# A block-causal mask written over the attention scores by VectorE instead of being added by two TensorE products per item

## The diff under test

The tile that held the mask's two operands goes, with the writes that filled it. TensorE issues only the two score products of an item. VectorE, once it has waited for them, writes 1e30 over the masked corner of both banks (64 partitions, 2 x 64 elements), drains, and takes the minimum as before.

```diff
@@ build_trunk @@
-    mask, _ = place("mask", [P, P + 64], BF16, o)
@@ scores(n), TensorE @@
             for m in range(2):
                 r = slice(64 * m, 64 * m + 64)
                 b = score_bank(n) + m
-                pe.matmul(ps[:, b, 0:w], qT[r, pair, i * P:(i + 1) * P], kT[r, pair, 0:w],
-                          start=True, stop=False, skip_group_check=True)
-                mm = pe.matmul(ps[:, b, w - 64:w], mask[r, 0:P], mask[r, P:P + 64],
-                               start=False, stop=True, skip_group_check=True)
+                mm = pe.matmul(ps[:, b, 0:w], qT[r, pair, i * P:(i + 1) * P], kT[r, pair, 0:w], start=True, stop=True)
             mm.then_inc(scores_done, 1)
@@ VectorE, before the heads are normed @@
-        dve.memset(mask[:], 0.0)
-        dve.drain()
-        for r in (0, 64):
-            dve.memset(mask[r:r + 1, 0:64], MASKED)
-            dve.memset(mask[r:r + 1, P:P + 64], 1.0)
@@ least_scores(n), VectorE @@
             dve.wait_ge(scores_done, n + 1)
+            dve.memset(ps[0:64, score_bank(n):score_bank(n) + 2, P * i + 64:P * i + P], MASKED)
+            dve.drain()
             dve.tensor_reduce(soft[:, n % 4, 0:2], ps[:, score_bank(n):score_bank(n) + 2, 0:P * (i + 1)], AX.X, ALU.min
                               ).then_inc(bias_ready, 1)
```

## What the kernel has to compute

```python
for q0 in range(0, s, Q_BLOCK):            # Q_BLOCK = 128, s = 512
    q1 = q0 + Q_BLOCK
    qb, kb, vb = q[:, :, q0:q1], k[:, :, :q1], v[:, :, :q1]
    sc = jnp.einsum("bhqd,bhkd->bhqk", qb, kb).astype(f32) * scale
    qpos = jnp.arange(q0, q1)
    kpos = jnp.arange(q1)
    mask = (kpos[None, :] // CHUNK) <= (qpos[:, None] // CHUNK)     # CHUNK = 64
    p = jax.nn.softmax(jnp.where(mask, sc, -jnp.inf), axis=-1)
    p = p.reshape(b, DIFF_HEADS, 2, Q_BLOCK, q1)
    a = p[:, :, 0] - lam * p[:, :, 1]
    outs.append(jnp.einsum("bhqk,bhkd->bhqd", a.astype(v.dtype), vb))
```

## Baseline

| what | value |
|---|---|
| median of 3 runs | 1933.17 us (1932.73 to 1935.15) |
| the profiled execution | 1933.41 us, span 1931.6 us |
| TensorE (PE) busy, all products | 1904.6 us (99% of the span) |
| VectorE (DVE) busy | 807.6 us (42%) |
| ScalarE (ACT) busy | 720.1 us (37%) |
| mean granted TensorE clock | 0.998 of full speed |
| the mask products (L591) | 64, from 847.0 to 956.0 us into the span, 189 ns median of one |
| the minima (L1733) | 32, from 847.3 to 956.9 us, 816 ns median of one |

### One profiled run, no edit

The page is one execution under the profiler, slowest core; times in us unless marked ns, Lnnn a source line. Parts: engine busy times, 40 slices in busy tenths (PEclk is TensorE's granted clock), DMA queues, the critical chain, the costliest instruction groups (busy, mean ns, idle before and its releaser), DMA issues.

```text
span 1931.6 us, 29393 instructions
## 1 busy us (share of the span) xinstructions
PE 1904.6 (99%) x11982; PEld 1647.8 (85%) x11982; DVE 807.6 (42%) x1237; ACT 720.1 (37%) x1125; POOL 546.0 (28%) x297
## 2 busy tenths in 40 slices
PE   9999999999999999999999999999999999999998
PEld 8888788888888887877669999999999877888887
DVE  6365552200000007856742110110101676899997
ACT  5332232332222215366630000000010565878785
POOL 4457664365445544442121002000010100200010
PEclk9999999999999999999999999999999999999999
DMA  9523223233333332320009999788887787999993
GB/s 350 183 77 92 72 96 101 77 109 98 98 99 97 94 100 87 88 88 28 29 3 400 368 333 332 277 302 307 308 301 277 264 284 265 411 408 393 374 394 149
DMA packets 283561, 396.66 MB, mean 205 GB/s; under 512 B 11712, under 2 KB 190912, under 8 KB 283424
## 3 DMA queue, kind: packets, MB, share of 16 engines
q1 hardware_dynamic: 279488, 382.13, 56.5%
q0 software_dynamic: 3936, 12.62, 1.6%
HBM read 374.94 MB, written 21.08 MB: 205 GB/s over the span
## 4 chain that ended last, share of the span: by engine, by line
PE 94%; issue 3%; DVE 1%; DMA 1%; ACT 1%; POOL 0%; SPq 0%; POOLq 0%; ACTq 0%; DVEq 0%
PE ps L2146 16%; PE ps L2153 8%; PE ps L2210 6%; PE ps L2212 6%; PE ps L2211 6%; PE ps L415 6%; PE ps L416 6%; PE ps L417 6%; PE ps L433 3%; PE ps L434 3%; PE ps L435 3%; PE ps L562 2%; PE ps L564 2%; PE ps L563 2%; PE ps L450 1%
## 5 line engine op out<-in xcount | busy, mean ns | idle before, releaser
L1282 POOL TENSOR_TENSOR w_lo<-raw,w_hi 128x1024 fp32r<-128x1024 f32 x158 | 382.2, 2428 | 337.7 <-ACT w_hi L978 337.6
L2003 DVE TENSOR_TENSOR s_lo<-s_raw,s_hi 128x1024 fp32r<-128x1024 f32 x264 | 318.8, 1246 | 44.1 <-ACT s_hi L2407 36.2
L2407 ACT ACTIVATE s_hi<-s_raw 128x1024 fp32r<-128x1024 f32 x264 | 273.0, 1060 | 70.3 <-PE ps L2212 45.2
L978 ACT ACTIVATE w_hi<-raw 128x1024 fp32r<-128x1024 f32 (+1 forms) x159 | 164.5, 1043 | 194.8 <-PE ps L435 116.6
L415 PE MATMUL ps<-act_a_hi,w_hi 128*128 128x512 f32 x520 | 202.8, 390 | 0.0
L416 PE MATMUL ps<-act_a_lo,w_hi 128*128 128x512 f32 x520 | 202.4, 389 | 0.0
L417 PE MATMUL ps<-act_a_hi,w_lo 128*128 128x512 f32 x520 | 202.3, 389 | 0.0
L2751 DVE TENSOR_TENSOR hid<-ps,silu_g 128x160 f32<-128x160 f32 x88 | 28.6, 325 | 412.0 <-ACT silu_g L2367 411.8
L2367 ACT ACTIVATE silu_g<-ps 128x160 f32<-128x160 f32 x88 | 26.8, 304 | 450.0 <-PE ps L2146 441.3
L2530 POOL TENSOR_TENSOR sum_rows<-sum_rows,y_rows_sb 128x1024 f32<-128x1024 f32 (+1 forms) x12 | 28.5, 2378 | 581.5 <-ACT y_rows_sb L2372 320.3
L2146 PE MATMUL ps<-xT,w_gate 128*128 128x132 f32 x1408 | 173.3, 276 | 2.1 <-DMA w_up<-in_moe_w_up 1.8
(11 more groups left out here) (453 smaller groups left out, 3161.9 us busy)
## 6 DMA issues: line engine op xcount, KB each, us to landing
w_gate<-in_moe_w_gate SPq DMA_DIRECT2D x44, 1024.0 KB, 5.4
w_up<-in_moe_w_up SPq DMA_DIRECT2D x44, 1024.0 KB, 8.5
w_down<-in_moe_w_down SPq DMA_DIRECT2D x44, 1024.0 KB, 10.5
s_raw<-in_moe_w_gate SPq DMA_DIRECT2D x44, 1024.0 KB, 8.5
s_raw<-in_moe_w_up SPq DMA_DIRECT2D x44, 1024.0 KB, 7.4
s_raw<-in_moe_w_down SPq DMA_DIRECT2D x44, 1024.0 KB, 6.8
raw<-in_even_w_in SPq DMA_DIRECT2D x43, 512.0 KB, 3.7
raw<-in_attn_w_qkv SPq DMA_DIRECT2D x24, 512.0 KB, 3.7
```

The lines of the kernel that those rows point to most:

```text
L978: act.activation(w_hi[:, u % HL_SLOTS, 0:size(u)], raw[:, u % RAW_SLOTS, 0:size(u)], ACT.Copy).then_inc(hi_done, 1)
L1282: pool.tensor_tensor(w_lo[:, u % HL_SLOTS, 0:size(u)], raw[:, u % RAW_SLOTS, 0:size(u)], flat(w_hi[:, u % HL_SLOTS, 0:size(u)]), ALU.subtr ...
L2003: return eng.tensor_tensor(s_lo[u % S_HL][:], s_raw[u // 2 % S_RAW][:, u % 2, :], s_hi[u % S_HL][:].bitcast(F32), ALU.subtract)
L2407: act.activation(s_hi[u % S_HL][:], s_raw[q % S_RAW][:, u % 2, :], ACT.Copy).then_inc(s_high, 1)
```

## Forecast, written ahead of the run

The prediction took TensorE to set the pace for most items: 26 at −0.18 us (−4.7) and five at +0.3 (+1.5) gave −3.2 us, passed on to the end by a 99% TensorE kernel: 1930.0 us, range 1926.0 to 1935.5.

## On the chip

About level: a run takes 0.13% more time than it did.

The changed kernel takes 1935.53 us (median of 20 executions, 1933.64 to 1937.84) against 1933.37 us for the kernel before in the same comparison (median of 20, one of them an outlier of 7857 us). The ratio is 1.0013, 95% interval 1.0007 to 1.0019: slower by some 2.5 us (2.2 us between the medians), where 3.2 us less had been forecast.

A forecast was written before the change was run, and what follows sets the result against it.

The forecast's parts named there:

- The value of the mask products: In TensorE's 1.09 us step at 512 columns, 0.15 to 0.2 us was the mask's; 32 items hold at most about 6 us.
- The write's price: On VectorE, the 128-element write into PSUM on half the partitions plus a drain was counted at 0.25 to 0.35 us per item.
- Hidden while value pieces fill TensorE: In items 3 to 18, VectorE's idle time hides the write's 0.25 to 0.35 us per item.
- From 928 us on it gains once more: From 928 to 962 us output pieces fill TensorE (31.79 of 34 us busy), so it gains again, with little slack left.
- five items without other work for TensorE: Between 905 and 928 us, some five items without filler follow VectorE's chain and lose about 0.3 us each, +1.5 us together.
- The strongest way to the other side: Slower write or GpSimd hold-up: VectorE paces some 14 items from 905 us at +0.5 us, lower clock longer; about 1937.5 us; slower 0.14.
- The sum of the forecast: Over the attention's items: 26 at −0.18 us is −4.7, five at +0.3 is +1.5, together −3.2 us.

## Afterwards

### Why the prediction was wrong

It forecast a gain of 3.2 us; the kernel became slower, 1935.53 us against 1933.37 us. The main cause is that VectorE's write and its drain, 0.24 us, stand between the scores and the minimum in each item, in a chain through ScalarE's exponentials and copies to TensorE's transposes. TensorE waits for that chain in the second half of the attention, and there the change costs 1.6 us, while all that leaving out the mask products saved in the first half was 0.3 us. Two kernels show it: with the change in items 17 to 31 alone the attention became 1.5 us longer at full clock (118.71 to 120.22 us) and the time was 1935.26 us (1.0009 of before, 1.0000 to 1.0018); with the change in items 0 to 16 alone it became 0.2 us shorter (118.48 us) and the time was 1931.87 us (0.9994, 0.9985 to 1.0003).

Point by point:

- **The value of the mask products was mis-sized.** The prediction read 0.15 to 0.2 us of a 1.09 us step as the mask's, by charging it with an exposed weight load behind it. Without the products the step is 1.06 us. In each of items 0 to 16, at every width, it shrank by 0.03 us. The weight load stays exposed without them; it seems to belong to the change from score products on 64 rows to products on 128 rows. The page TensorE: Matmul & The Clock Gate of the Trainium skill, section "Step-by-step: what each phase is for", says that weight loads are pulled ahead of running products where the row groups don't conflict or the load targets the background weight buffer. This load was not pulled ahead: it starts with its own product, at 909.51 us, and that product's step is 0.34 us instead of 0.23, with the mask products and without them. Thirty-two items at 0.03 us could never give more than 1.0 us.
- **The write's price was about right.** 0.25 to 0.35 us an item was counted; 0.165 us and 0.07 us of drain were measured, and where VectorE waits for the scores the minimum starts 0.26 us later behind them (1.26 us instead of 1.00 at 384 columns).
- **"Hidden while value pieces fill TensorE" was nearly right.** The changed kernel reaches item 17 in 59.29 us instead of 59.59: 16 steps together saved 0.6 us, and 0.3 us was lost in one early step (from the score product of item 3 to that of item 4, 4.54 to 4.83 us), where TensorE is not always busy (2.67 of 3 us from 861 us in the kernel before, 2.34 in the changed one). With the write added and the products kept, that step made the first half longer, by 0.25 us in all.
- **"From 928 us on it gains once more" was the wrong sign.** TensorE's busy time of 31.79 in 34 us was taken to mean that TensorE sets the pace. From item 24 to the end the attention became longer by 0.9 us (33.95 to 34.81), because short waits for ScalarE's copies and VectorE's results stand between the output pieces: from 928 to 962 us 1.7 us of them in the profile before, 3.5 us in the one after. Compared with the kernel that has the change in items 0 to 16 alone, the loss comes on every second step: 0.3 us at the start of item 24, which closes the stretch before, then 0.1, 0.3 and 0.2 us at the starts of items 26, 28 and 30, and 0.3 us behind the start of item 31. That fits a loop that holds the write once in two steps, as the transposes of one step wait for a copy that ScalarE makes behind the exponentials of the step before; this reading of the loop was not tested by itself.
- **In items 17 to 23 the loss was seen, and overrated:** five items without other work for TensorE were to lose 0.3 us each, 1.5 us in all; it was 0.7 us, on three steps (to the starts of items 19, 20 and 24), set beside the kernel that has the change in items 0 to 16 alone. The waits from which it was read, 3.8 us for copies and 1.2 us for a difference, came from an execution with the half clock; the kernel with the change in items 0 to 16 alone, profiled at full clock and without the write in these items, had no such wait for a difference.
- **The strongest way to the other side named the right parts:** VectorE's chain pacing the items from 905 us on, and a lower clock more often. It put 0.5 us on 14 items; it was 0.1 us on 15, as the mean of a loss that about half of the steps show. The sum of the forecast also left out one of the 32 items (26 and five), which changes nothing here.

The sum at full clock is −0.3 + 0.7 + 0.9 = +1.3 us (118.71 to 120.02 us for the attention; 118.71 is the kernel before with spare products in TensorE's idle time, as its profile without them had the half clock). With such spare products the two kernels lie 1.26 us apart, 1932.48 and 1933.74 us, though on two chips. Executions at the same mean granted clock show the loss too: at 0.999 the changed kernel took 1933.64 and 1933.67 us (2 of 20 executions), the kernel before 1931.34 to 1932.74 us (15 of 33); at 0.998 it took 1934.60 to 1935.60 us (9) against 1933.46 to 1934.22 us (13). So the clock alone is not the cause. By these medians the gap is 1.8 and 1.5 us; as the third digit of the clock stands for 1.9 us of 1932, they can hold some of the clock's share.

The rest of the measured 2.2 us between the medians, about 0.9 us, is put down to the clock, and this is not shown by a trace. The changed kernel's 20 executions had a mean granted clock of 0.9977, those 33 of the kernel before, from a later comparison, 0.9981; over 1932 us that is 0.8 us of clock. Spare products, which leave the chain as long as it was, took the changed kernel from 1935.53 to 1933.74 us, but the kernel before from 1934.18 to 1932.48 us as well: both pay for the clock, and the runs do not tell how much more the changed one pays. No profiled execution of the changed kernel had a half clock within the attention, and all the profiled ones end with 2.8 to 5.5 us at half clock; where the additional stretches fall stays open.

### What to carry to other kernels

A short product that follows longer ones on the same engine may cost almost nothing, so before moving one away, read the step with and without it, and ask whether a weight load beside it would stay. The work that takes its place has to be priced in the chain that it joins, step by step: an engine that is busy for 93% of a window can still wait for another one's results in some of its steps, as TensorE did here for 1.7 of 34 us, and then a longer chain makes it wait longer. Where only part of the items are paced by the engine that is relieved, make the change in those alone: here that would have been items 0 to 16, at 1931.87 us no worse than before and, by the traces, 0.2 us of attention shorter.

### What the runs showed of the hardware

- Two mask products of 64 columns, whose rows show 189 ns each, lengthened TensorE's step by 0.03 us at each of the four widths.
- TensorE's clock was halved in one profile and not in another after nearly the same stretch: 1.19 us busy of 3 us in the profile of before, where the clock then fell for about 3.4 us, and 1.20 us busy of 3 us in the changed kernel's, where it stayed whole. The longest idle time there was 2.12 us in the profile where the clock fell, and 2.21 to 2.38 us in four in which it did not; what decides between them stays open. The half clock and the held difference made that execution's attention 1.9 us longer (120.57 against 118.71 us at full clock).
- Fifteen spare products where TensorE only waits for others altered no stretch of the attention by more than 0.02 us in the changed kernel, and took its median down by 1.8 us (that of the kernel before by 1.7 us).
